# Two raw weight slots, three split-weight slots and loops written out in a two-layer decoder trunk

## The chip, the cores and the metric

The kernel runs on one core of a Trainium2 chip. The metric is the device time of one execution in microseconds (us). The program gives work to five engines: TensorE (PE: matmuls, and PEld, the loading of their weights), VectorE (DVE), ScalarE (ACT), GpSimd (POOL) and SyncE (SP, which here only issues DMAs). Each engine runs its own list of instructions in order and waits on semaphores for the others.

## The reference

Two decoder layers on x of 512 tokens by 1024 channels, all in float32. Cut to what matters here:

```python
h = rmsnorm(x, norm_g[i]);  proj = h @ w_in[i]          # 1024 x 8992, cut into the columns of three mixers
ya = forgetting_attention(...) * silu(za)               # branch A, 8 heads
yb = nsa_attention(...) * silu(zb)                      # branch B: compressed, selected and window keys
yc = differential_attention(...) * silu(zc)             # branch C, two softmax maps a head
g = sigmoid(mg)                                         # 3 x 1024 gate columns
x = x + (g0 * (ya @ w_br_a) + g1 * (yb @ w_br_b) + g2 * (yc @ w_br_c)) @ w_out[i]
x = x + sigmoid(x @ w_ple_gate[i]) * (p[i] @ w_ple[i])
```

A final RMSNorm closes the trunk.

## The kernel before, in words

Every projection is cut into **tiles** of 128 output columns by all 512 tokens: 127 tiles a layer, numbered t. A tile has 8 groups of 128 input rows (4 for the branch projections `bra`, `brb`, `brc`, 2 for `ple`). Each group is three matmuls of 128x512 (L774 to L776): the weights are split into a high part and a remainder (`w_hi`, `w_lo`), and so is the moving operand. The tiles `w1k` and `w1v` are of another form, eight matmuls of 128x256 (L787, L788).

A tile's weights go through three steps. SP loads them into a **raw slot** (`raw`, `static_load`, L624), ACT copies them rounded into `w_hi` (`hi`, L1095, two halves), DVE writes `raw - w_hi` into `w_lo` (`lo`, L1329, two halves). A raw slot is free for a new load when the `lo` of its tile is done. A split slot (`w_hi` and `w_lo`) is free when the matmuls of its tile are done. There are `RAW = 4` raw slots and `SPL = 2` split slots, so `hi(t + 2)` waits until PE has finished tile t. Two PSUM banks (`Dn`) take the tiles in turn; PE may write tile t + 2 when ACT or DVE have read the bank of tile t (the evacuation).

The first 89 tiles (up to T0) are woven into the attention of twelve units by `make_schedule`, which gives one list of `items`. Every engine walks the same list: `mm` is a group of a tile, `S` are score matmuls, `T` the transposes of the probabilities, `V` the value matmuls, `end` the end of a tile, `vt` the transposes of a value tile four to five groups after its end. At `end` of tile t, ACT and DVE evacuate tile t and split the weights of tile t + 2. `weight_halves` says which halves of the split come ahead of the evacuation and which behind it: behind it when the next tile has 8 groups, ahead of it when it is short, one and one when it is `w1k` or `w1v`, with exceptions. At the same item SP loads tile t + 6, which waits until `lo(t + 2)` has freed its slot.

After T0 the tiles are alone on PE: `brc` and `mgc` tiles in turn up to T1, eight `out` tiles up to T2, then eight pairs of a `gate` tile (8 groups) and a `ple` tile (2 groups). Of these stretches four `mgc`/`brc` pairs and all eight `out` tiles are written as hardware loops (`Fori`, two rounds each) on PE, ACT and DVE; inside them `hi` and `lo` always split 1024 columns. In a gate pair ACT does the first half of `hi` for the next gate, the `tanh` of this gate, the second half, then `hi` for the next `ple`. Layer 1 then starts with four value tiles `va`, whose first two tiles' weights are split at the end of layer 0 (L1283, L1734). In layer 1 PE also puts four transposes between a gate and its `ple` (L1041).

At the start of a layer SP issues four raw loads, then eight small parameter loads (L663; in layer 1 behind a wait for the end of layer 0), then the loads of tiles 4 and 5.

Of the kernel before, what the change touches and what calls it, by code (L numbers as in the profile page):

```python
# [32 lines left out]
P = 128  # L33
# [13 lines left out]

RAW = 4
SPL = 2
NP_ = 4  # L50
# [50 lines left out]
def weight_halves(tiles, t):  # L101

    nxt = tiles[t + 1][0] if t + 1 < len(tiles) else None
    if nxt in ("w1k", "w1v"):
        return ((), (0, 1)) if tiles[t][0] == "za" else ((0,), (1,))
    if nxt and kt(nxt) == 8 and tiles[t][0] not in ("kcb", "vcb"):
        return (), (0, 1)
    return (0, 1), ()

# [176 lines left out]
def hybrid_trunk(nc, x, p, positions, norm_g, w_in, b_forget, cmp_pe_k, cmp_w1_k, cmp_b1_k, cmp_w2_k,  # L286
# [5 lines left out]
    NM = D // P  # L292
# [6 lines left out]
    T0 = len(tiles)  # L299
# [92 lines left out]
    with ctx:  # L392
# [139 lines left out]
        def ring(L, t, slots):  # L532

            return (t + L * T3) % slots
# [66 lines left out]
        with nc.Block() as block:  # L601

            @block.sync
            def _(sp):
# [12 lines left out]
                for L in range(DEPTH):  # L617
# [44 lines left out]
                    for dst, src in small:  # L662
                        sp.dma_start(dst, src).then_inc(M["par2_ld"], 16)  # L663
                    for t in range(RAW, 6):
                        static_load(t)
                    for it in items:
                        if it[0] == "end" and tiles[it[1]][0] in ROTATED:

                            n = rots.after(it[1])
                            src = qf if tiles[it[1]][0] == "qb" else rx  # L670
                            sp.wait_ge(M["act_evac"], act_evac.after(it[1]))
                            if n > 1:
                                sp.wait_ge(M["put_s"], put_before[tiles[it[1]][:2]])
                            for a, b in ((0, 32), (32, 0), (64, 96), (96, 64)):
                                sp.dma_start(rs[a:a + 32, :], src[b:b + 32, :]).then_inc(M["sw_ld"], 16)  # L675
                        if it[0] == "end" and it[1] + 6 < T0 + 4:
                            static_load(it[1] + 6)
                        if it[0] == "put":
                            place(M, sp, it[1])
# [64 lines left out]
            def _(pe):  # L744
# [15 lines left out]
                for L in range(DEPTH):  # L760
# [231 lines left out]
                    pe.wait_ge(M["dve_evac"], DE0 + 1)  # L992
                    with pe.Fori(0, NM // 2 - 2) as i:
                        for j in range(4):
                            t = T0 + 2 + j
                            kind = ("mgc", "brc")[j % 2]
                            if kind == "mgc":
                                pe.wait_ge(M["act_evac"], i * 2 + (AE0 + j // 2))
                            else:
                                pe.wait_ge(M["dve_evac"], i * 2 + (DE0 + 2 + j // 2))  # L1000
                            for k in range(kt(kind)):
                                if k in (0, kt(kind) // 2):
                                    pe.wait_ge(M["dve_lo"], i * 8 + (2 * t + 1 + (k > 0)))
                                dense(kind, t, k)
                    for t in range(T1 - 4, T1):
# [18 lines left out]

                    with pe.Fori(0, NM // 4) as i:
                        for j in range(4):
                            t = T1 + j
                            pe.wait_ge(M["dve_evac"], i * 4 + (DE1 + j - 1))
                            for k in range(NM):
                                if k in (0, NM // 2):  # L1030
                                    pe.wait_ge(M["dve_lo"], i * 8 + (2 * t + 1 + (k > 0)))
                                if j == 0:
                                    pe.wait_ge(M["dve_merge"], k + 1)
                                dense("out", t, k)

# [39 lines left out]
            def _(act):  # L1075
# [3 lines left out]
                for L in range(DEPTH):  # L1079
                    M, raw_ld, last_layer = MM[L], raw_lds[L], L == DEPTH - 1  # L1080
                    def hi(t, i=None, k=8, parts=(0, 1)):

                        sl, n = ring(L, t, SPL), (kt(kind_of(t)) if i is None else k) * P
                        if i is None:
                            act.wait_ge(raw_ld[t % RAW], landed_at(t))
                            if t >= SPL:
                                act.wait_ge(M["pe_dense"], t - SPL + 1)
                            elif L:
                                act.wait_ge(MM[L - 1]["pe_dense"], slot_user(t, SPL) + 1)
                        else:  # L1090
                            act.wait_ge(raw_ld[t % RAW], i * 16 + landed_at(t))
                            act.wait_ge(M["pe_dense"], i * 4 + (t - SPL + 1))
# [29 lines left out]
                    for it in items:  # L1122
# [13 lines left out]
                        elif what == "end":  # L1136
                            t = it[1]
                            kind, n, s = tiles[t]
                            D = Dn[ring(L, t, 2)]
                            ahead, behind = weight_halves(tiles, t)  # L1140
                            if ahead:
                                hi(t + 2, parts=ahead)
                            if kind in ACT_EVAC:
# [34 lines left out]
                            if kind in ("w1k", "w1v") and n == 3:  # L1178
                                act.wait_ge(M["dve_evac"], dve_evac.after(t))
                                A(hth, hacc, ACT.Tanh, scale=0.5).then_inc(M["act_hid"], 1)  # L1180
                            if behind:
                                hi(t + 2, parts=behind)
                        elif what == "flat":
# [53 lines left out]
                    hi(T0 + 3)  # L1237
                    with act.Fori(0, NM // 2 - 2) as i:
                        for j in range(4):
                            t = T0 + 2 + j  # L1240
                            hi(t + 2, i)
                            if j % 2 == 0:
# [19 lines left out]
                    with act.Fori(0, NM // 4) as i:  # L1262
                        for j in range(4):
                            t = T1 + j
                            hi(t + 2, i)
                            act.wait_ge(M["dve_evac"], i * 4 + (DE1 + j + 1))
# [42 lines left out]
            def _(dve):  # L1309
                dve.wait_ge(i_const, 17)  # L1310
                for L in range(DEPTH):
# [11 lines left out]

                    def lo(t, i=None, k=8, parts=(0, 1)):
                        sl, n = ring(L, t, SPL), (kt(kind_of(t)) if i is None else k) * P
                        for h in parts:
                            half = slice(h * n // 2, (h + 1) * n // 2)
                            dve.wait_ge(M["act_hi"], 2 * t + 1 + h if i is None else i * 8 + (2 * t + 1 + h))
                            TT(w_lo[:, sl, half], raw[:, ring(L, t, RAW), half], f(w_hi[:, sl, half]), ALU.subtract).then_inc(M["dve_lo"], 1)  # L1329
# [100 lines left out]
                    for it in items:  # L1430
# [22 lines left out]
                        elif what == "end":  # L1453
                            t = it[1]
                            kind, n, s = tiles[t]
                            Db = Dn[ring(L, t, 2)]
                            ahead, behind = weight_halves(tiles, t)
                            lo(t + 2, parts=ahead)
                            if kind in DVE_EVAC:
# [36 lines left out]
                            elif kind in ("bra", "brb"):  # L1496
# [172 lines left out]
                    for n in range(2):  # L1669
# [7 lines left out]
                        TT(acc[:, n, :], acc[:, n, :], rt[:], ALU.add).then_inc(M["dve_acc"], 1)  # L1677
                    with dve.Fori(0, NM // 2 - 2) as i:
                        for j in range(4):
                            t = T0 + 2 + j  # L1680
                            lo(t + 2, i)
                            if j % 2:
# [30 lines left out]
                    with dve.Fori(0, NM // 4) as i:  # L1713
                        for j in range(4):
                            t = T1 + j
                            xm = xT[:, bass.ds(i * 4 + j, 1), :].rearrange("p a s -> p (a s)")
                            lo(t + 2, i)
                            dve.wait_ge(M["pe_dense"], i * 4 + (t + 1))
# [91 lines left out]
```

## Time and profile before

| | |
|---|---|
| median of 3 runs (lowest to highest) | 1508.64 us (1507.59 to 1510.21) |
| time of the profiled execution | 1507.86 us |
| span of its instructions | 1506.0 us |
| granted TensorE clock | 0.997 |
| busy: PE, DVE, ACT, POOL | 98%, 62%, 42%, 5% of the span |
| DMA engines busy, HBM traffic | 37.9%, 80 GB/s |

The profile is of one execution. Its own time is 1507.86 us, 0.78 us under the median of the runs; 1.9 us of it lie outside the span of the instructions. A matmul's record includes the time in the pipeline, so records of neighbouring matmuls overlap and the busy share of PE says little about what it lost; the spacing of the starts says more.

### The profile page before, as it was taken

The numbers are of one execution on the slowest core, as the hardware profiler recorded it, in microseconds if no ns is written. First come the engines' busy times: TensorE is split into PE (matmuls) and PEld (weight loads), VectorE is DVE, ScalarE is ACT, GpSimd is POOL, SyncE is SP. The second block draws the span as 40 slices with busy tenths as digits, with TensorE's granted clock in tenths as the row PEclk, the third lists the DMA queues.
The fourth block names the chain that finished last, engine by engine and source line by source line (L and its number), as shares of the span: only waits on it lengthen the run. The fifth ranks groups of instructions, "written<-read, shape, count | busy, mean of one in ns | idle before, by whom it ended". The sixth has DMA issues, their size and how long they took to land.

```text
span 1506.0 us, 22241 instructions
## 1 busy us (share of the span) xinstructions
PE 1476.4 (98%) x7765; PEld 1225.9 (81%) x7765; DVE 939.5 (62%) x2197; ACT 635.4 (42%) x1499; POOL 75.4 (5%) x79
## 2 busy tenths in 40 slices
PE   8999999999999999999999999999999999999997
PEld 6778888888888887887787887888888888878885
DVE  6866765655656676454576668655555666755544
ACT  6543434444444444343444434344344444434343
POOL 1000000000001000000100000000000010000011
PEclk9999999999999999999999999999999999999998
DMA  7324443324325553332332335423343354433232
GB/s 196 90 78 119 112 113 78 73 75 107 77 69 134 140 129 87 100 101 70 109 104 77 106 100 135 109 58 76 80 100 81 99 129 124 112 99 109 80 88 74
DMA packets 259262, 150.48 MB, mean 100 GB/s; under 512 B 47482, under 2 KB 247764, under 8 KB 259156
## 3 DMA queue, kind: packets, MB, share of 16 engines
q1 hardware_dynamic: 259156, 149.11, 37.9%
q8 instruction: 61, 1.00, 0.3%
q14 instruction: 45, 0.37, 0.1%
HBM read 118.67 MB, written 2.10 MB: 80 GB/s over the span
## 4 chain that ended last, share of the span: by engine, by line
PE 79%; DVE 8%; DMA 4%; ACT 3%; SPq 2%; issue 2%; POOL 1%; ACTq 0%; DVEq 0%
PE D L774 21%; PE D L776 20%; PE D L775 19%; PE Ob L965 7%; PE T L943 4%; DMA arena<-rcs 3%; DVE w_lo L1329 2%; PE S L930 2%; PE S L931 2%; SPq L593 1%; ACT w_hi L1095 1%; PE S L920 1%; DMA rcs<-rx 1%; SPq L675 1%; ACT probs L1207 1%
## 5 line engine op out<-in xcount | busy, mean ns | idle before, releaser
L774 PE MATMUL D<-h_hi,w_hi 128*128 128x512 f32 x1264 | 537.9, 426 | 2.7 <-DVE w_lo L1329 1.7
L776 PE MATMUL D<-h_lo,w_hi 128*128 128x512 f32 x1264 | 496.1, 392 | 0.0
L775 PE MATMUL D<-h_hi,w_lo 128*128 128x512 f32 x1264 | 494.3, 391 | 0.0
L1329 DVE TENSOR_TENSOR w_lo<-raw,w_hi 128x512 fp32r<-128x512 f32 (+2 forms) x504 | 292.9, 621 | 256.3 <-ACT w_hi L1095 255.2
L1095 ACT ACTIVATE w_hi<-raw 128x512 fp32r<-128x512 f32 (+2 forms) x504 | 263.5, 569 | 245.8 <-PE D L776 243.5
L1207 ACT ACTIVATE probs<-probs,nmax 128x128 f32<-128x128 f32 (+3 forms) x256 | 142.0, 555 | 331.6 <-DVE nmax L1580 331.5
L776 PEld LDWEIGHTS D<-h_lo,w_hi 128*128 128x128 f32 x1264 | 237.2, 188 | 53.1
L774 PEld LDWEIGHTS D<-h_hi,w_hi 128*128 128x128 f32 x1264 | 238.8, 189 | 45.7 <-issue 6.3
L775 PEld LDWEIGHTS D<-h_hi,w_lo 128*128 128x128 f32 x1264 | 239.3, 189 | 30.3 <-issue 0.5
L1580 DVE CUSTOM_DVE_ANT_0 probs<-S,maskb 128x128 f32<-128x128 f32 (+3 forms) x256 | 115.1, 487 | 25.0 <-PE S L931 12.3
L556 DVE COPY pT<-T 128x128 f32<-128x128 f32 (+3 forms) x160 | 77.6, 487 | 59.5 <-PE T L943 59.0
L943 PE MATMUL T<-ident,probs 128*128 128x128 f32 x560 | 98.3, 273 | 4.2 <-ACT probs L1207 4.2
L965 PEld LDWEIGHTS Ob<-v_b,pT 128*128 128x128 f32 x640 | 91.0, 190 | 11.5 <-issue 0.3
L943 PEld LDWEIGHTS T<-ident,probs 128*128 128x128 f32 x560 | 72.0, 140 | 30.5 <-ACT probs L1207 8.9
L774 PE MATMUL D<-y_hi,w_hi 128*128 128x512 f32 x224 | 92.1, 411 | 0.0
L776 PE MATMUL D<-y_lo,w_hi 128*128 128x512 f32 x224 | 87.6, 391 | 0.0
L729 POOL TENSOR_TENSOR rcs<-rcs,sinT 128x512 f32<-128x512 f32 x28 | 37.9, 1355 | 993.0 <-DMA rcs<-rx 621.6
L775 PE MATMUL D<-y_hi,w_lo 128*128 128x512 f32 x224 | 87.4, 390 | 0.0
L965 PE MATMUL Ob<-v_b,pT 128*128 128x64 f32 x640 | 85.1, 263 | 0.0
L965 PEld LDWEIGHTS Ob<-v_ac,pT 128*128 128x128 f32 x480 | 67.2, 190 | 8.1 <-issue 1.4
L965 PE MATMUL Ob<-v_ac,pT 128*128 128x64 f32 (+1 forms) x480 | 65.7, 267 | 0.5 <-DVE y_q L1640 0.5
L930 PE MATMUL S<-arena 128*128 128x128 f32 (+3 forms) x192 | 59.0, 319 | 1.2 <-DMA arena<-rcs 0.9
(249 smaller groups left out, 1602.4 us busy)
## 6 DMA issues: line engine op xcount, KB each, us to landing
raw<-in_w_in_dram SPq DMA_DIRECT2D x124, 512.0 KB, 3.9
arena<-rcs SPq DMA_DIRECT2D x48, 256.0 KB, 4.4
raw<-in_w_in_dram SPq DMA_DIRECT2D x32, 256.0 KB, 3.7
arena<-rcs SPq DMA_DIRECT2D x64, 128.0 KB, 2.3
raw<-in_w_out_dram SPq DMA_DIRECT2D x16, 512.0 KB, 4.0
raw<-in_w_ple_gate_dram SPq DMA_DIRECT2D x16, 512.0 KB, 4.1
rcs<-rx SPq DMA_DIRECT2D x80, 64.0 KB, 2.0
raw<-in_cmp_w_k_dram SPq DMA_DIRECT2D x8, 512.0 KB, 3.7
```

What stands on the lines that cost most here:

```text
L556: eng.tensor_copy(pT[:, k % 2, 0:n], Tr[k % 2][:, 0:n]).then_inc(M["pt_dve_s"], 1)
L729: pool.tensor_tensor(rs[:], rs[:], sinT[:], ALU.mult).then_inc(M["pool_rot"], 1)
L774: pe.matmul(o, w_hi[:, sl, cs], hi[:, k, :], start=(k == 0), stop=False)
L775: pe.matmul(o, w_lo[:, sl, cs], hi[:, k, :], start=False, stop=False)
L776: ins = pe.matmul(o, w_hi[:, sl, cs], lo[:, k, :], start=False, stop=last)
L930: pe.matmul(Sc[h][:, 0:n], qx, part(at + 2 * h)[:, 0:n], start=True, stop=False)
L943: ins = pe.transpose(Tr[k % 2][:, j * P:(j + 1) * P], src[:, j * P:(j + 1) * P], ident[:])
L965: ins = pe.matmul(Ob[:, oc], pT[:, k % 2, j * P:(j + 1) * P], vs(j), start=(j == 0), stop=(j == i))
L1095: A(w_hi[:, sl, half], raw[:, ring(L, t, RAW), half], ACT.Copy).then_inc(M["act_hi"], 1)
L1207: A(probs[:, r % NP_, 0:n], probs[:, r % NP_, 0:n], ACT.Exp, scale=-1.0, bias=nmax[:, r % 8:r % 8 + 1], accum_out=sums[:, u % 2, i, c:c + ...
L1329: TT(w_lo[:, sl, half], raw[:, ring(L, t, RAW), half], f(w_hi[:, sl, half]), ALU.subtract).then_inc(M["dve_lo"], 1)
L1580: dve.tensor_tensor_reduce(probs[:, r % NP_, 0:n], Sc[r % 2][:, 0:n], maskb[:, S - n:S], -1.0, 3.0e38, ALU.add, ALU.min, nmax[:, r % 8:r % ...
```

## The change

`RAW` goes from 4 to 2 and `SPL` from 2 to 3. `hi(t + 2)` then waits for PE to finish tile t - 1 instead of tile t. `weight_halves` is gone: at every tile's end, and at every gate, both halves of the split come ahead of the evacuation on ACT and on DVE. SP's lead goes from six tiles to four, and at a layer's start two raw loads stand ahead of the small parameter loads and two behind them. The four hardware loops are written out, because three slots don't repeat after four tiles; `hi` and `lo` lose their arguments for a loop counter, and the four-group tiles in there are split with 512 columns.

```diff
-RAW = 4
-SPL = 2
+RAW = 2
+SPL = 3
...
-                    for t in range(RAW, 6):
+                    for t in range(RAW, 4):
                         static_load(t)
...
-                        if it[0] == "end" and it[1] + 6 < T0 + 4:
-                            static_load(it[1] + 6)
+                        if it[0] == "end" and it[1] + 4 < T0 + RAW:
+                            static_load(it[1] + 4)
...
-                    with pe.Fori(0, NM // 2 - 2) as i:
+                    for i in range(NM // 2 - 2):
...
-                                dense(kind, t, k)
+                                dense(kind, t + 4 * i, k)
...
-                    def hi(t, i=None, k=8, parts=(0, 1)):
+                    def hi(t, parts=(0, 1)):
...
                             kind, n, s = tiles[t]
                             D = Dn[ring(L, t, 2)]
-                            ahead, behind = weight_halves(tiles, t)
-                            if ahead:
-                                hi(t + 2, parts=ahead)
+                            hi(t + 2)
                             if kind in ACT_EVAC:
                                 act.wait_ge(M["pe_dense"], t + 1)
...
-                            if behind:
-                                hi(t + 2, parts=behind)
...
-                        weights_ahead(t, (0,))
+                        weights_ahead(t, (0, 1))
                         act.wait_ge(M["pe_dense"], t + 1)
                         act.wait_ge(M["dve_evac"], DE2 + m - 1)
                         A(th[:, m % 2, :], Dn[ring(L, t, 2)][:], ACT.Tanh, scale=0.5).then_inc(M["act_evac"], 1)
-                        weights_ahead(t, (1,))
                         weights_ahead(t + 1, (0, 1))
...
-                            ahead, behind = weight_halves(tiles, t)
-                            lo(t + 2, parts=ahead)
+                            lo(t + 2)
                             if kind in DVE_EVAC:
                                 dve.wait_ge(M["pe_dense"], t + 1)
...
-                            lo(t + 2, parts=behind)
```

**Place one:** ACT from the last gate of layer 0 into layer 1. `th<-D` is the tanh that evacuates the gate, `w_hi<-raw` a split (here of layer 1's first two tiles, then of its third), `y_f<-D` the copy that evacuates layer 1's first value tile. Before:

```order
L1297 ACTIVATE probs<-xT 128x512
L1283 ACTIVATE w_hi<-raw 128x512
L1290 ACTIVATE th<-D 128x512
L1283 ACTIVATE w_hi<-raw 128x512 x3
L1295 ACTIVATE h_hi<-xT,par 128x512
L1297 ACTIVATE probs<-xT 128x512
L1177 ACTIVATE y_f<-D 128x512
L1095 ACTIVATE w_hi<-raw 128x512 x2
```

and with the change:

```order
L1278 ACTIVATE probs<-xT 128x512
L1265 ACTIVATE w_hi<-raw 128x512 x2
L1272 ACTIVATE th<-D 128x512
L1265 ACTIVATE w_hi<-raw 128x512 x2
L1276 ACTIVATE h_hi<-xT,par 128x512
L1278 ACTIVATE probs<-xT 128x512
L1081 ACTIVATE w_hi<-raw 128x512 x2
L1161 ACTIVATE y_f<-D 128x512
```

Both halves of the split now stand ahead of the tanh, as at the seven gates before this one, and the split of layer 1's third tile stands ahead of the first value tile's copy.

**Place two:** SP from the last loads of layer 0 into layer 1; `raw<-in_w_in_dram 128x8x128` is the load of a tile, the rows of L663 are the small loads. Before:

```order
L624 DMA raw<-in_w_ple_dram 128x2x128
L624 DMA raw<-in_w_in_dram 128x8x128 x4
L663 DMA y_f<-in_cmp_w_k_dram 128x2x64 x2
L663 DMA y_f<-in_cmp_w_v_dram 128x2x64
L663 DMA qf<-in_cmp_b_k_dram 64x256
L663 DMA pcT<-in_cmp_b_v_dram 64x256
L663 DMA bfor<-in_b_forget_dram 8x1
L663 DMA tmp<-in_diff_lam_dram 128x256
L663 DMA lconst<-in_layer_consts_dram 128x2
L624 DMA raw<-in_w_in_dram 128x8x32
```

and with the change:

```order
L614 DMA raw<-in_w_ple_dram 128x2x128
L614 DMA raw<-in_w_in_dram 128x8x128 x2
L653 DMA y_f<-in_cmp_w_k_dram 128x2x64 x2
L653 DMA y_f<-in_cmp_w_v_dram 128x2x64
L653 DMA qf<-in_cmp_b_k_dram 64x256
L653 DMA pcT<-in_cmp_b_v_dram 64x256
L653 DMA bfor<-in_b_forget_dram 8x1
L653 DMA tmp<-in_diff_lam_dram 128x256
L653 DMA lconst<-in_layer_consts_dram 128x2
L614 DMA raw<-in_w_in_dram 128x8x128 x2
```

The loads of tiles 2 and 3 now stand where the loads of tiles 4 and 5 stood, behind the small ones.

**Place three:** SP around T0 of layer 0. `y_f<-in_p_dram` loads p behind a wait for the last attention output (`dve_ysplit` 12); the rows of `in_w_in` and `in_w_br_c` after it are `mgc` and `brc` tiles. Before:

```order
L624 DMA raw<-in_w_in_dram 128x8x128 x3
L624 DMA raw<-in_w_br_c_dram 128x4x128 x2
L624 DMA raw<-in_w_in_dram 128x8x128
L624 DMA raw<-in_w_br_c_dram 128x4x128
L682 DMA y_f<-in_p_dram 128x4x256
```

and with the change:

```order
L614 DMA raw<-in_w_in_dram 128x8x128 x3
L614 DMA raw<-in_w_br_c_dram 128x4x128 x2
L672 DMA y_f<-in_p_dram 128x4x256
L614 DMA raw<-in_w_in_dram 128x8x128
L614 DMA raw<-in_w_br_c_dram 128x4x128
```

The loads of the third and fourth tile after T0 have moved behind the load of p and its wait.

## Rows read from the trace of the kernel before

**Rows 1.** The page, busy time, share of the span and instructions of PE and PEld

```profile
PE 1476.4 (98%) x7765; PEld 1225.9 (81%) x7765; DVE 939.5 (62%) x2197; ACT 635.4 (42%) x1499; POOL 75.4 (5%) x79
```

**Rows 2.** The list of waits of PE: us in total, times, longest us

```profile
PE T L943 <- ACT probs L1207: 4.2, 8, 0.7
PE D L774 <- DVE w_lo L1329: 3.6, 12, 0.7
...
PE S L930 <- DMA arena<-rcs: 0.9, 2, 0.7
...
PE D L787 <- DVE arena L1436: 0.5, 2, 0.2
```

**Rows 3.** Timeline of PE, from a ple tile into a gate, layer 0: start, us, what

```profile
715.29 0.39 PE L776 MATMUL D<-y_lo,w_hi 128*128 128x512 f32 x1
715.91 0.47 PE L774 MATMUL D<-arena,w_hi 128*128 128x512 f32 x1 [0.24 <-DVE w_lo L1329]
...
723.23 0.47 PE L774 MATMUL D<-arena,w_hi 128*128 128x512 f32 x1 [0.24 <-DVE w_lo L1329]
```

**Rows 4.** Timeline of PE over the second round's start in a hardware loop

```profile
616.61 0.39 PE L776 MATMUL D<-y_lo,w_hi 128*128 128x512 f32 x1
616.84 0.39 PE L774 MATMUL D<-h_hi,w_hi 128*128 128x512 f32 x1
...
617.97 0.39 PE L776 MATMUL D<-h_lo,w_hi 128*128 128x512 f32 x1
```

**Rows 5.** Timeline of ACT at the same gate as rows 3

```profile
714.41 0.63 ACT L1095 ACTIVATE w_hi<-raw 128x512 fp32r<-128x512 f32 x1 [1.94 <-PE D L776]
```

**Rows 6.** The list of waits of PE, 1434 to 1500 us, the gates of layer 1

```profile
PE D L774 <- DVE w_lo L1329: 0.2, 1, 0.2
```

**Rows 7.** Timeline of ACT, DVE and PE at layer 1's first softmax

```profile
801.25 1.14 ACT L1095 ACTIVATE w_hi<-raw 128x512 fp32r<-128x512 f32 x2
802.41 1.28 ACT L1207 ACT_TABLE_LOAD   x1
...
802.07 1.28 DVE L1329 TENSOR_TENSOR w_lo<-raw,w_hi 128x512 fp32r<-128x512 f32 x2
...
803.17 0.39 PE L776 MATMUL D<-h_lo,w_hi 128*128 128x512 f32 x1
804.26 0.33 PE L943 MATMUL T<-ident,probs 128*128 128x128 f32 x1 [0.70 <-ACT probs L1207]
```

**Rows 8.** Timeline of DVE, what runs just ahead of two later softmax steps

```profile
815.11 1.23 DVE L1436 TENSOR_TENSOR arena<-v_b,arena 128x1024 fp32r<-128x1024 f32 x1
...
848.35 1.28 DVE L1329 TENSOR_TENSOR w_lo<-raw,w_hi 128x512 fp32r<-128x512 f32 x2
```

**Rows 9.** Timeline of ACT, DVE and PE before layer 1's tile vwb

```profile
935.93 0.57 ACT L1159 ACTIVATE th<-D 128x512 f32<-128x512 f32 x1
936.41 1.14 ACT L1095 ACTIVATE w_hi<-raw 128x512 fp32r<-128x512 f32 x2
...
936.60 0.69 DVE L1479 SCALAR_TENSOR_TENSOR zs<-th,D 128x512 f32<-128x512 f32 x1 [0.92 <-ACT th L1159]
...
937.95 0.50 PE L774 MATMUL D<-h_hi,w_hi 128*128 128x512 f32 x1 [0.69 <-DVE w_lo L1329]
```

**Rows 10.** Timeline of ACT, PE and SP after the first value tile of each layer

```profile
22.25 0.60 ACT L1177 ACTIVATE y_f<-D 128x512 f32<-128x512 f32 x1
23.12 0.60 PE L855 MATMUL Mb<-ident,y_f 128*128 128x128 f32 x4
...
758.73 4.62 SPq L624 DMA_DIRECT2D raw<-in_w_in_dram  x4
763.46 0.60 PE L855 MATMUL Mb<-ident,y_f 128*128 128x128 f32 x4
```

**Rows 11.** The page, DMA issues: KB each, median us to landing

```profile
raw<-in_w_in_dram SPq DMA_DIRECT2D x124, 512.0 KB, 3.9
```

**Rows 12.** Instructions on the tile raw, 690 to 760 us: its loads

```profile
DMA to landing us min/median/max: 2.1/4.2/5.9
```

More of the change, by code:

```diff
@@ L98, in steps @@
     return 4 if kind in ("w1k", "w1v") else kt(kind)
[L101 to L108, printed above, removed]
 class Count:
@@ L1023, in _ @@
                         ins.then_inc(M["pe_p"], 1)
-                    with pe.Fori(0, NM // 4) as i:
+                    for i in range(NM // 4):
                         for j in range(4):
@@ L1033, in _ @@
                                     pe.wait_ge(M["dve_merge"], k + 1)
-                                dense("out", t, k)
+                                dense("out", t + 4 * i, k)
                     def xg_transpose(m):
@@ L1080, in _ @@
                     M, raw_ld, last_layer = MM[L], raw_lds[L], L == DEPTH - 1
-                    def hi(t, i=None, k=8, parts=(0, 1)):
[L1083 to L1092, printed above, removed]
+                    def hi(t, parts=(0, 1)):
+                        sl, n = ring(L, t, SPL), kt(kind_of(t)) * P
+                        act.wait_ge(raw_ld[t % RAW], landed_at(t))
+                        if t >= SPL:
+                            act.wait_ge(M["pe_dense"], t - SPL + 1)
+                        elif L:
+                            act.wait_ge(MM[L - 1]["pe_dense"], slot_user(t, SPL) + 1)
                         for h in parts:
@@ L1237, in _ @@
                     hi(T0 + 3)
-                    with act.Fori(0, NM // 2 - 2) as i:
+                    for i in range(NM // 2 - 2):
                         for j in range(4):
                             t = T0 + 2 + j
-                            hi(t + 2, i)
+                            hi(t + 2 + 4 * i)
                             if j % 2 == 0:
@@ L1261, in _ @@
                         A(y_hi[:, c, :], b[:], ACT.Copy).then_inc(M["act_p"], 1)
-                    with act.Fori(0, NM // 4) as i:
+                    for i in range(NM // 4):
                         for j in range(4):
                             t = T1 + j
-                            hi(t + 2, i)
+                            hi(t + 2 + 4 * i)
                             act.wait_ge(M["dve_evac"], i * 4 + (DE1 + j + 1))
@@ L1322, in _, with lo @@
                     TT, STT, TS, RED = dve.tensor_tensor, dve.scalar_tensor_tensor, dve.tensor_scalar, dve.tensor_reduce
-                    def lo(t, i=None, k=8, parts=(0, 1)):
-                        sl, n = ring(L, t, SPL), (kt(kind_of(t)) if i is None else k) * P
+                    def lo(t, parts=(0, 1)):
+                        sl, n = ring(L, t, SPL), kt(kind_of(t)) * P
                         for h in parts:
                             half = slice(h * n // 2, (h + 1) * n // 2)
-                            dve.wait_ge(M["act_hi"], 2 * t + 1 + h if i is None else i * 8 + (2 * t + 1 + h))
+                            dve.wait_ge(M["act_hi"], 2 * t + 1 + h)
                             TT(w_lo[:, sl, half], raw[:, ring(L, t, RAW), half], f(w_hi[:, sl, half]), ALU.subtract).then_inc(M["dve_lo"], 1)
@@ L1677, in _ @@
                         TT(acc[:, n, :], acc[:, n, :], rt[:], ALU.add).then_inc(M["dve_acc"], 1)
-                    with dve.Fori(0, NM // 2 - 2) as i:
+                    for i in range(NM // 2 - 2):
                         for j in range(4):
                             t = T0 + 2 + j
-                            lo(t + 2, i)
+                            lo(t + 2 + 4 * i)
                             if j % 2:
@@ L1712, in _ @@
                         TT(y_lo[:, c, :], b[:], f(y_hi[:, c, :]), ALU.subtract).then_inc(M["dve_p"], 1)
-                    with dve.Fori(0, NM // 4) as i:
+                    for i in range(NM // 4):
                         for j in range(4):
@@ L1716, in _ @@
                             xm = xT[:, bass.ds(i * 4 + j, 1), :].rearrange("p a s -> p (a s)")
-                            lo(t + 2, i)
+                            lo(t + 2 + 4 * i)
                             dve.wait_ge(M["pe_dense"], i * 4 + (t + 1))
```

## The prediction, made before the changed kernel had run

> **What bounds the kernel.** I read the page first: PE is busy for 98% of the span [rows 1], so nothing but PE's own list can set the end, and what the change can move is the time in which PE stands between two matmuls. The list of waits of PE says who ends these waits [rows 2]. Two releasers lead: the exponentials of the softmax on ACT (4.2 us, 8 times) and `w_lo`, the second step of the weight split on DVE (3.6 us, 12 times). Then I read the timelines around those waits. The idle time in the list is less than what a wait costs, because a matmul's record covers the pipeline behind it: undisturbed, six starts in a row lie 1.36 us apart together, 0.227 us each [rows 4], and from one gate of layer 0 to the next PE takes 7.32 us where its 30 matmuls need 6.80; so a wait listed with 0.24 us costs 0.52 [rows 3]. At the softmax 803.17 to 804.26 is 1.09 us, 0.86 above the spacing, listed with 0.70 [rows 7]. I use a wait's start-to-start cost, listed time plus about 0.16, wherever I have only the list.
>
> **The gates.** ACT starts the split for the next gate at 714.41, released by PE [rows 5]: the split slot is that of the gate which PE has just ended. Only the short `ple` tile of six matmuls hides split and subtraction, and PE waits. With three slots the slot is that of the `ple` one pair back, long done, so the split runs while the gate does. The waits go. Their count: the list's 12 hold seven in layer 0 (eight gates, the first of which follows an `out` tile), one in layer 1 [rows 6] (there four transposes between gate and `ple` hide the rest), two of 0.69 us [rows 9] and two small ones. A ninth stands at layer 1's first tile under a line of its own; I price it like the others. 9 x 0.52 = **-4.7**.
>
> **The small waits.** 3.6 - 8 x 0.24 - 2 x 0.69 leaves 0.3 us for two waits; with 0.16 each on top, **-0.6**, by the same reason.
>
> **The tile vwb, once a layer.** Here the order costs. ACT comes late to the tile's end, from a softmax. Before, the tanh runs at 935.93, DVE's product `zs` at 936.60, and the split follows [rows 9]; PE waits for the split until 937.95. Now two halves (1.14 us with their overlap, 1.04 to the next start) go first: tanh 936.97 to 937.54, product to about 938.5, and since that product frees the bank, PE starts about 938.55. Two layers x 0.6 = **+1.2**. Bound from below: 0, if ACT reaches the tile's end earlier; from above: a whole product and tanh more, 1.3 a layer.
>
> **The softmax waits.** Before the first one ACT does the split (801.25, two halves) between PE's end of the tile and the table load at 802.41, and DVE does `w_lo` at 802.07 [rows 7]. Both have waited for PE to leave a slot; now they run earlier, and the table load and the maximum move up by about 1.1 us, more than the 0.86 that PE loses. Later `w_lo` of 1.28 us stands just ahead of a softmax's maximum in the same way, at 848.35 [rows 8]; I take that for the others too, save one a layer, where the work ahead of it is another subtraction (815.11), which nothing moves. So six of eight: (4.2 + 8 x 0.16) x 6/8 = **-4.1**. Bounds: 0, if the maximum then waits for scores of PE, and -5.5.
>
> **Other waits on DVE.** PE waits twice, 0.5 us, for the split of the compressed keys' input (`D L787 <- DVE arena`) [rows 2]. `w_lo` stands ahead of it too, because its slot came free with PE's tile; it moves up: 0.5 + 2 x 0.16 = **-0.8**. The waits for key transfers (0.9 us) [rows 2] I count at nothing: transfers and weight loads share SP and the DMA engines and may gain or lose their own size.
>
> **The layer starts.** In layer 0 ACT copies the first value tile at 22.25, having come late from other work, and PE transposes it at 23.12 [rows 10]. With the split first the copy runs 1.04 later, 23.29 to 23.89: +0.8, and a restart. In layer 1 the load of tile 2, which stood in slots 3 and 4 long before, now goes out where tile 4's did, at 758.73 [rows 10], and lands 3.9 us later [rows 11], 762.63; two halves 1.04, copy 0.60: 764.27 against 763.46 in the trace, +0.8. ACT stands in that wait and DVE behind it, but their next work for PE is due later. Together **+1.8**; bounds 0 and, with a landing of 5.9 [rows 12], +3.8.
>
> **T0.** The load of the third tile after T0 now goes out when the last attention output is split. The same event lets PE into two `brc` tiles, 24 matmuls or 5.4 us. Landing 4.2 [rows 12] and the first halves of split and subtraction (about 1.2) make 5.4: hidden, with no margin. Counted at 0, bound +1.7 a layer by the 5.9 landing.
>
> **The fewer raw slots.** A load goes out at the same event as before, `lo(t + 2)`, but serves a tile two earlier. In the gate pairs, the tightest place, the cycle of a slot is landing 4.2, split and subtraction about 1.75: 5.95 us, in a pair of 6.80. Hidden by 0.85; counted at 0, and a rival below.
>
> **The loops written out.** At the second round's start PE's matmuls keep their spacing, 616.61 to 616.84 [rows 4]; the branch costs PE nothing, and I count 0. By the Trainium skill (Runtime: NRT & Kernel Launch, section Instruction fetch mechanics) a taken branch to a page outside the current window stalls the engine for a fetch, and full unrolling is preferred; by that rule the sum would fall further. The trace does not bear it out at this branch.
>
> **The sum:** -4.7 - 0.6 + 1.2 - 4.1 - 0.8 + 1.8 = -7.2 us. Against the profiled execution's own 1507.86 us that makes 1500.7. The median of the runs is 0.78 higher, 1508.64; from it I forecast **1501.4 us**.
>
> **Rivals.** *Nothing is gained (chance 0.09).* The softmax gain stays away, because the maximum waits for something else, and the order split-before-evacuation costs at more tiles than vwb: -7.2 + 4.1 = -3.1, and three more such places at 0.6 in one layer bring -1.3: 1507.3 us. For it speaks that sixteen `w1k` and `w1v` tiles are as short as the tile ahead of vwb; against it, that the list shows no wait for an evacuation among its larger entries.
>
> *Slower (0.05).* The two raw slots bind in the gate pairs. It decides from a landing of 4.2 + 0.85 = 5.05 us on; each pair is then longer by what is above it. At 5.9 us, the longest landing there [rows 12], fifteen pairs lose 0.85 each, 12.8, and the gates' -4.7 is gone: 1508.64 - 2.5 + 12.8 = 1518.9 us. For it: a gate load and a `ple` load now go out together more often. Against: the median is 4.2, and a third split slot lets a late load catch up.
>
> *Faster still (0.04).* The branches do stall, four taken ones on PE, in places that I did not look at. The nearest price is the shortest landing of a load, 2.1 us [rows 12]: 4 x 2.1 = 8.4 more, 1493.0 us. The Trainium skill's rule on branches, named above, would have it so; the row at one of the four speaks against.
>
> That the change does not do what it says I exclude by the order: the split stands ahead of the tanh and of the copies.
>
> **How the numbers follow.** The forecast has 0.82. Its bounds: without the costs at vwb and at the starts, and with no other gain, 1501.4 - 3.0 = 1498.4, a little less with the key transfers: 1497.5. Upwards half the softmax gain fails (+2.0) and the starts or T0 cost 2.5 more: 1506.0. I give 1497.5 to 1506.0, which leaves out the slower and the still faster rival and most of the first. A measurement of this kernel tells about 0.2% from no change, 3.0 us: faster means below 1505.6. Faster 0.86, same 0.09, slower 0.05.
>
> **What would show it.** In the list of waits of PE the twelve waits for `w_lo` should be gone, and the gates of layer 0 should follow each other every 6.8 us. The waits for the exponentials should fall to about two. A new wait for an evacuation of about 0.7 to 1.5 us should stand at vwb and before the first value transposes of each layer. The prediction is wrong if ACT's list shows waits for raw loads that PE then pays for, if gates stay 7.3 us apart, or if the softmax waits are still eight.

## The result, and the profile after

The changed kernel takes 1497.01 us (median of 4 runs, 1495.93 to 1498.67) against 1509.22 us for the kernel before on the same chip: ratio 0.9922, 95% interval 0.9909 to 0.9934. That is a gain of 11.8 us by the ratio and of 12.2 between the medians. The forecast was 1501.4 us, 1497.5 to 1506.0: the direction was right, but the gain is 4 to 5 us larger than the 7.2 forecast, and the time lies 0.5 us under the range. The profiled execution took 1496.63 us with a span of 1494.8.

PE's busy time on the page, against [rows 1]; it fell by less than the span, since it holds much of the waiting:

```profile
PE 1469.7 (98%) x7765; PEld 1227.9 (82%) x7765; DVE 946.6 (63%) x2197; ACT 628.0 (42%) x1499; POOL 74.7 (5%) x79
```

The list of waits of PE after (us in total, times, longest us), against [rows 2]:

```profile
PE D L764 <- DVE zs L1459: 2.7, 2, 1.4
PE Mb L845 <- ACT y_f L1161: 2.0, 2, 1.3
...
PE T L933 <- ACT probs L1189: 0.6, 2, 0.3
PE S L920 <- DMA arena<-rcs: 0.6, 1, 0.6
...
PE S L910 <- DVE arena L1455: 0.3, 1, 0.3
```

All twelve waits for `w_lo` are gone, and six of the eight for the exponentials. In their place stand waits for evacuations: `zs` (vwb, once a layer), `y_f` (the first value tile of each layer) and `arena` (a key tile's evacuation, once).

The gates, timelines of PE and ACT after (start, us, what), against [rows 3, 5]:

```profile
697.84 0.39 PE L766 MATMUL D<-y_lo,w_hi 128*128 128x512 f32 x1
698.07 0.39 PE L764 MATMUL D<-arena,w_hi 128*128 128x512 f32 x1
...
704.87 0.39 PE L764 MATMUL D<-arena,w_hi 128*128 128x512 f32 x1
...
700.94 1.14 ACT L1081 ACTIVATE w_hi<-raw 128x512 fp32r<-128x512 f32 x2
...
703.71 0.60 ACT L1272 ACTIVATE th<-D 128x512 f32<-128x512 f32 x1 [1.63 <-PE D L766]
```

From gate to gate it is now 704.87 - 698.07 = 6.80 us, where it was 7.32. ACT does the split at 700.94, in the middle of the gate, and then waits for PE only with the tanh.

The first softmax of layer 1, timelines of ACT, DVE and PE after, against [rows 7]:

```profile
795.99 1.28 ACT L1189 ACT_TABLE_LOAD   x1
797.28 0.40 ACT L1189 ACTIVATE probs<-probs,nmax 128x128 f32<-128x128 f32 x1
...
796.07 0.69 DVE L1455 SCALAR_TENSOR_TENSOR arena<-D,arena 128x512 fp32r<-128x512 f32 x1 [2.17 <-ACT arena L1148]
796.68 0.28 DVE L1559 CUSTOM_DVE_ANT_0 probs<-S,maskb 128x128 f32<-128x128 f32 x1
...
797.79 0.39 PE L766 MATMUL D<-h_lo,w_hi 128*128 128x512 f32 x1
798.02 0.27 PE L933 MATMUL T<-ident,probs 128*128 128x128 f32 x1
```

Neither the split nor the subtraction stands between the evacuation and the softmax any more; PE's step from 797.79 to 798.02 is the undisturbed 0.23 where it was 1.09.

What the order costs, timelines of ACT, DVE and PE before vwb in layer 1, against [rows 9], and of ACT, PE and SP at the start of layer 1, against [rows 10]:

```profile
927.50 1.14 ACT L1081 ACTIVATE w_hi<-raw 128x512 fp32r<-128x512 f32 x2
928.54 0.57 ACT L1143 ACTIVATE th<-D 128x512 f32<-128x512 f32 x1
...
929.36 0.68 DVE L1459 SCALAR_TENSOR_TENSOR zs<-th,D 128x512 f32<-128x512 f32 x1
...
930.19 0.47 PE L764 MATMUL D<-h_hi,w_hi 128*128 128x512 f32 x1 [1.35 <-DVE zs L1459]
...
751.39 7.93 SPq L614 DMA_DIRECT2D raw<-in_w_in_dram  x4
...
756.35 1.15 ACT L1081 ACTIVATE w_hi<-raw 128x512 fp32r<-128x512 f32 x2 [7.71 <-DMA raw<-in_w_in_dram]
757.40 0.58 ACT L1161 ACTIVATE y_f<-D 128x512 f32<-128x512 f32 x1
...
758.03 0.66 PE L845 MATMUL Mb<-ident,y_f 128*128 128x128 f32 x4 [1.28 <-ACT y_f L1161]
```

At vwb the split on ACT delays the tanh, the subtraction on DVE (928.15 to 929.44) stands ahead of the product, and PE waits 1.35 us for the bank that the product frees, where it waited 0.69 for the split. At layer 1 the load of tile 2 goes out at 751.39 (the first of the four in its row). ACT's split waits for it until 756.35, 5.0 us later, where the prediction took 3.9, and the value tile's copy stands behind the split.

A step is the time from the start of one matmul to the start of the next. Setting every step of one profile against the same step of the other gives the account (us; profiled executions, span 1506.0 to 1494.8):

| term | forecast | measured |
|---|---|---|
| gates | -4.7 | -4.6 |
| small waits for `w_lo` | -0.6 | -0.7 |
| vwb | +1.2 | +1.3 |
| softmax | -4.1 | -4.4 |
| compressed keys | -0.8 | -1.0 |
| layer starts | +1.8 | +2.1 |
| scores behind a key tile's evacuation (new) | 0 | +0.4 |
| key transfers | 0 | -1.3 |
| T0 and after | 0 | -0.9 |
| tiles after scores at 107.66 and 846.79 | 0 | -0.4 |
| the rest | 0 | -1.7 |
| sum | -7.2 | -11.2 |

The priced terms hold within 0.3 us each. The missing 4 us lie where I had counted nothing. Of the rest, 1.0 came in steps that changed by less than 0.06 each, 0.3 in the second score matmul behind three of the key transfers, and 0.3 in the last transposes. A second profile of each kernel (`before_again` and `after_again`, below) gives 11.3 us in place of 11.2.

### The profile page after: what moved, and what is told of

The parts are those of the page before. It is cut to its first block, busy times and chain, and to the rows that moved or that the text cites. A ratio compares the mean times of both kernels' runs of the same rounds, so it can differ in the third digit from the quotient of the medians.

```text
span 1494.8 us, 21863 instructions
## 1 busy us (share of the span) xinstructions
PE 1469.7 (98%) x7765; PEld 1227.9 (82%) x7765; DVE 946.6 (63%) x2197; ACT 628.0 (42%) x1499; POOL 74.7 (5%) x79
## 4 chain that ended last, share of the span: by engine, by line
PE 89%; DVE 4%; ACT 2%; issue 2%; DMA 1%; SPq 1%; POOL 0%; ACTq 0%; POOLq 0%; DVEq 0%
PE D L764 23%; PE D L766 22%; PE D L765 22%; PE Ob L955 7%; PE T L933 4%; PE S L921 2%; PE S L920 2%; PE S L910 1%; DVE w_lo L1310 1%; PE Mb L971 1%; PE Mb L845 1%; PE Ob L959 1%; DMA arena<-rcs 1%; ACT w_hi L1081 1%; PE D L777 1%
## 5 line engine op out<-in xcount | busy, mean ns | idle before, releaser
L1081 ACT ACTIVATE w_hi<-raw 128x512 fp32r<-128x512 f32 (+2 forms) x504 | 256.7, 558 | 60.7 <-DMA raw<-in_w_in_dram 44.9
L955 PEld LDWEIGHTS Ob<-v_b,pT 128*128 128x128 f32 x640 | 91.1, 191 | 11.3 <-issue 0.2
```

The costliest lines, as they stand in the source:

```text
L955: ins = pe.matmul(Ob[:, oc], pT[:, k % 2, j * P:(j + 1) * P], vs(j), start=(j == 0), stop=(j == i))
```

## The experiments

The theory from here on: the third slot frees the gates and the small waits by itself; the softmax needs the moved order as well; loops and raw slots do nothing; the key transfers gained because SP, held up less by `lo`, issues them earlier. The rivals stand with each run. Ratios are to the kernel before, on the same chip.

### Loops written out alone, and with two raw slots

`loops_only`: slots and order of before, all four loops as in the change.

```diff
-                    with pe.Fori(0, NM // 2 - 2) as i:
+                    for i in range(NM // 2 - 2):
```

> The kernel before with its four hardware loops written out and nothing else changed. My theory (the branch costs PE nothing, all of the gain is slots and order): 1509.2 us, within 1.0 of the kernel before. Rival (branches stall the engines, up to 2.1 us at each of four on PE, and writing the loops out is what gains, in part): 1500 to 1507 us.

`raw2_only` adds `-RAW = 4` `+RAW = 2` and SP's lead of four.

> The loops written out, and two raw slots with SP's lead of four in place of four slots with a lead of six; two split slots and the old order of split and evacuation. My theory (a load goes out at the same event, lo of a tile, so two raw slots cost nothing): 1509.2 us, within 1.0 of the kernel before, and ACT's waits for raw loads in the gate pairs not paid by PE. Rival (a landing of over 5 us binds in the gate pairs or at a layer's start): 1511 us or more, with waits of PE for w_lo behind them.

Measured: 1507.27 us, ratio 0.9989 (0.9979 to 0.9998), and 1507.38 us, the same ratio and interval. So two raw slots cost nothing against four, as forecast. But both are a little faster than before, and faster than the 1508.2 to 1510.2 that I had expected: the interval just misses 1. In both profiles one thing is gone at the same place in both layers: PE's step from the second `brc` tile after T0 into the first `mgc` tile is 0.29 us shorter. That is PE's entry into the first loop. My first reason was that the loops split 1024 columns even for a `brc` tile.

Another step grew by as much, in layer 1 alone: the one into the compressed keys' tile, from 0.63 to 0.92. Timelines of PE and ACT, the kernel before and then `loops_only`:

```profile
899.48 0.40 PE L776 MATMUL D<-h_lo,w_hi 128*128 128x512 f32 x1
899.97 1.16 ACT L1095 ACTIVATE w_hi<-raw 128x512 fp32r<-128x512 f32 x2 [5.22 <-PE D L776]
...
907.89 0.35 PE L787 MATMUL D<-w_hi,arena 128*128 128x256 f32 x1 [0.23 <-DVE arena L1436]
```

```profile
899.79 0.40 PE L776 MATMUL D<-h_lo,w_hi 128*128 128x512 f32 x1
900.58 1.15 ACT L1091 ACTIVATE w_hi<-raw 128x512 fp32r<-128x512 f32 x2 [5.51 <-PE D L776]
...
908.49 0.36 PE L787 MATMUL D<-w_hi,arena 128*128 128x256 f32 x1 [0.53 <-DVE arena L1432]
```

ACT starts its split 0.09 us after the end of the tile's last matmul in the kernel before, and 0.39 after it in `loops_only`. No loop stands near, and neither instruction has changed. The same 0.29 us stand in `raw2_only`, `loops_wide` and `pe_loop`; with three slots the wait is gone. Its cause stays open. So what the loops' writing out shows in the steps is 0.57 gained and 0.29 lost.

`loops_wide`: loops written out, the wide split kept.

```diff
-sl, n = ring(L, t, SPL), kt(kind_of(t)) * P
+sl, n = ring(L, t, SPL), (8 if T0 + 4 <= t < T0 + 12 or T1 + 2 <= t < T1 + 10 else kt(kind_of(t))) * P
```

> The loops written out, two split and four raw slots, old order, but in the stretches that were loops the split still takes 1024 columns at every tile, as in the loops. My theory (what writing out gained at T0, 0.29 us a layer, is the shorter split of a branch-C tile ahead of its evacuation on DVE, not the missing branch): the waits of 0.29 us at the first merge-gate matmuls after T0 are back in both layers, 1507.9 us against 1507.3 for loops_only. Rival (the branch itself): those two waits stay away.

Measured: 1507.81 us, ratio 0.9995 (0.9986 to 1.0004); the two waits stay away. That reason fell.

`pe_loop`: as `loops_only`, with PE's first loop a hardware loop again.

```diff
-                    for i in range(NM // 2 - 2):
+                    with pe.Fori(0, NM // 2 - 2) as i:
...
-                                dense(kind, t + 4 * i, k)
+                                dense(kind, t, k)
```

> The loops written out as in loops_only, save one: PE's loop over the merge-gate and branch-C pairs is a hardware loop again. Since the wide split did not bring the 0.29 us waits after T0 back, the theory is now the loop's entry: PE waits there for DVE's product, and what enters the loop stands behind that wait, so that PE starts its first matmul about 0.35 us after the product's end where it is 0.06 without the loop. Expected: the two waits of 0.28 to 0.29 us at the first merge-gate matmuls after T0 are back, about 0.6 us more than loops_only in all. Rival (ACT's or DVE's loop entry, or the scatter of executions): the first matmul still follows the product by 0.06 us.

Timelines of DVE and PE at the entry: the kernel before, `loops_only`, `pe_loop`.

```profile
599.35 0.68 DVE L1675 SCALAR_TENSOR_TENSOR qf<-th,D 128x512 f32<-128x512 f32 x1
...
600.38 0.49 PE L774 MATMUL D<-h_hi,w_hi 128*128 128x512 f32 x1 [0.27 <-DVE qf L1675]
```

```profile
599.89 0.68 DVE L1671 SCALAR_TENSOR_TENSOR qf<-th,D 128x512 f32<-128x512 f32 x1
...
600.63 0.50 PE L774 MATMUL D<-h_hi,w_hi 128*128 128x512 f32 x1
```

```profile
602.31 0.68 DVE L1671 SCALAR_TENSOR_TENSOR qf<-th,D 128x512 f32<-128x512 f32 x1
...
603.33 0.49 PE L774 MATMUL D<-h_hi,w_hi 128*128 128x512 f32 x1 [0.28 <-DVE qf L1671]
```

PE starts 0.35 us after the product's end before (600.38 - 600.03), 0.06 after it without the loop (600.63 - 600.57), and 0.34 with PE's loop back; in layer 1 the step grows by 0.28 likewise. So it comes with PE's own loop, whose entry stands behind the wait for the product (L992 of before). It costs 0.29 us a layer. What takes the time there is not shown: the set-up of the loop, the two waits against the loop counter ahead of the first matmul, or a delay like the one on ACT above, which needs no loop. By medians (1507.07 us, ratio 0.9993, 0.9984 to 1.0003) so small a thing can't be told.

### Slots alone, order alone

`slots_only`: the change, with `weight_halves` back on ACT and DVE and the gate's second half behind the tanh.

```diff
-                            hi(t + 2)
+                            ahead, behind = weight_halves(tiles, t)
+                            if ahead:
+                                hi(t + 2, parts=ahead)
...
+                            if behind:
+                                hi(t + 2, parts=behind)
```

> Slots alone: two raw and three split slots, loops written out, but the split where it was, behind the evacuation at tiles of eight groups, and the gate's second half behind the tanh. My theory (the gates and the small waits for w_lo need only the slot; the softmax, the compressed keys and the key transfers need the split to be moved ahead as well): gates -4.6, small waits -0.7, softmax and transfers 0, no cost at vwb and at the layers' starts: about 1503.9 us, 1503 to 1505, with the waits for the exponentials still at about 4 us. Rival (the slot frees the split by itself, the order in the program is without weight): 1497 us, with no waits for the exponentials.

`order_only`: the change with `RAW = 4`, `SPL = 2` and SP's lead of six.

> Order alone: four raw and two split slots as before, loops written out, but both halves of the split ahead of the evacuation at every tile and gate. My theory (the split still waits for PE's end of the tile, so the evacuation now comes about 1.1 us later everywhere): no gain at gates or softmax, the costs of vwb and the layers' starts on top, and more of them at short tiles: slower, 1511 to 1518 us. Rival (the order alone brings the softmax gain): 1504 to 1507 us.

Measured: `slots_only` 1498.13 us, ratio 0.9925 (0.9911 to 0.9938); `order_only` 1517.57 us, ratio 1.0052 (1.0038 to 1.0065). Waits of PE in `slots_only`:

```profile
PE T L943 <- ACT probs L1203: 2.5, 6, 0.7
...
PE D L774 <- DVE w_lo L1325: 1.4, 2, 0.7
```

and in `order_only`:

```profile
PE D L764 <- DVE zs L1459: 4.2, 5, 1.4
PE D L764 <- ACT th L1272: 3.4, 8, 0.4
PE T L933 <- ACT probs L1189: 2.5, 5, 0.8
PE D L764 <- DVE arena L1455: 2.0, 4, 0.7
...
PE D L764 <- ACT y_f L1161: 1.1, 2, 0.5
```

The time of `slots_only` is the rival's, and my 1503.9 us was wrong. But its list is not the rival's: the waits for the exponentials are still six, and vwb's wait for `w_lo` is there. Matmul by matmul, the third slot takes from `raw2_only` 4.5 us at the gates, 0.7 at the small waits, 1.2 at the compressed keys (0.3 of it what writing out the loops had cost there), 0.4 after the scores, and 1.5 at four softmax steps (at 111.9 us a half of the split that had already stood ahead of the evacuation no longer waits for PE). The order then takes 2.9 more at the softmax and gives back 1.3 at vwb, 2.3 at the starts and 0.4 at the key tile; with transfers, small steps and the program's first microseconds the profile ends 1.1 us earlier. The medians lie 1.1 us apart too, but each was taken beside its own runs of the kernel before, and by the ratios (0.9925 against 0.9922) the two can't be told apart. Without the slot the same order costs 10 us against `loops_only`, as my theory had it: the split waits for PE, and evacuations wait behind it. So the gain is the slot's; the order can only follow it, and is nearly a draw.

### The gates' wait put back

`gate_wait`: in the gate pairs the split waits as if there were two slots (and in the same way for layer 1's first two tiles).

```diff
-                            act.wait_ge(M["pe_dense"], t - SPL + 1)
+                            act.wait_ge(M["pe_dense"], t - (2 if t >= T2 else SPL) + 1)
```

> The change, with the old wait put back in the gate pairs alone: there the split of tile t waits until PE has ended tile t - 2, though three slots are there. My theory (the slot is what freed the gates): the nine waits of about 0.5 us come back, +4.3 to +4.7, 1501.3 to 1501.7 us; up to 0.4 more each (1505) if the tanh that now stands behind both halves becomes late as well. Rival (the gates gained by the place of the split, or by loads, not by the slot): 1497.0 us.

Measured: 1505.08 us, ratio 0.9978 (0.9969 to 0.9987): +7.9 on `after_again` on the same chip, the upper case. Its list of waits, and its timelines of ACT and PE at a gate:

```profile
PE D L764 <- ACT th L1272: 3.4, 8, 0.4
```

```profile
704.98 1.15 ACT L1081 ACTIVATE w_hi<-raw 128x512 fp32r<-128x512 f32 x2 [2.56 <-PE D L766]
706.04 0.58 ACT L1272 ACTIVATE th<-D 128x512 f32<-128x512 f32 x1
...
706.67 0.50 PE L764 MATMUL D<-arena,w_hi 128*128 128x512 f32 x1 [0.42 <-ACT th L1272]
...
714.23 0.50 PE L764 MATMUL D<-arena,w_hi 128*128 128x512 f32 x1 [0.43 <-ACT th L1272]
```

The gates are 7.56 us apart: with both halves ahead the tanh is late too, and PE waits for the bank it frees. In `slots_only`, with the old order and three slots, they are 6.80 apart. The slot is what freed the gates.

### The key transfers

`after_again` and `before_again` are the two kernels once more, unchanged. `sp_held` holds SP back:

```diff
                         if it[0] == "end" and it[1] + 4 < T0 + RAW:
+                            sp.wait_ge(M["pe_dense"], it[1] + 1)
+                            if tiles[it[1]][0] in DVE_EVAC:
+                                sp.wait_ge(M["dve_evac"], dve_evac.after(it[1]))
+                            else:
+                                sp.wait_ge(M["act_evac"], act_evac.after(it[1]))
                             static_load(it[1] + 4)
```

> The changed kernel itself once more, for a second profile of the same program and more runs of its time. Expected 1497.0 us, within 1.0. What it tells apart: if the waits for key transfers (the score matmuls behind the transfers, about 0.2 to 1.2 us at six places in the runs so far) are due to the order on SP, they stand in this profile as in the first one of the same program, within 0.1 us each; if they are the scatter of DMA landings from one execution to the next, some of the six differ by 0.3 us or more.

> The kernel before itself once more, for a second profile of the same program: 1508 to 1510 us. What scatters from one execution to the next shows as a difference between its two profiles; if the gain of 0.76 us at the score matmuls at 1291 us and of 0.31 us in the last transposes belongs to the change, both profiles of before have these waits alike, within 0.1 us; if they scatter, they differ by 0.3 us or more.

> The change, with SP made to wait for the evacuation of tile t before it loads tile t + 4 in the woven part, so that its swaps and puts behind that load go out no earlier than before. Theory A (the key transfers gained about 1.6 us because SP was released earlier): 1498.0 to 1499.0 us and the waits for transfers back to about 2 us in the list. Theory B (those waits only scatter from one execution to the next, and weights have time to spare): 1497.0 us, within 1.0.

Measured: 1497.14 us, ratio 0.9926 (0.9913 to 0.9940); 1508.00 us, 0.9997 (0.9987 to 1.0007); `sp_held` 1497.75 us, 0.9931 (0.9917 to 0.9944). The step from a tile's last matmul into score matmuls that wait for a transfer, in us from PE's timelines, at the six places (named by their time in before; 0.23 is undisturbed):

| kernel | 472 | 512 | 551 | 1211 | 1251 | 1291 |
|---|---|---|---|---|---|---|
| before | 0.43 | 0.48 | 0.51 | 0.60 | 0.45 | 1.08 |
| before_again | 0.48 | 0.45 | 0.53 | 0.61 | 0.41 | 1.38 |
| loops_only | 0.39 | 0.51 | 0.53 | 0.43 | 0.84 | 1.67 |
| raw2_only | 0.44 | 0.54 | 0.57 | 0.42 | 0.44 | 0.50 |
| pe_loop | 0.56 | 1.93 | 0.56 | 0.44 | 0.42 | 0.52 |
| slots_only | 0.23 | 0.24 | 1.17 | 0.23 | 0.56 | 0.23 |
| after | 0.23 | 0.98 | 0.23 | 0.23 | 0.30 | 0.32 |
| after_again | 0.23 | 1.10 | 0.29 | 0.23 | 0.27 | 0.23 |
| gate_wait | 0.23 | 1.07 | 0.28 | 0.23 | 0.34 | 1.25 |
| sp_held | 0.23 | 1.26 | 0.75 | 0.23 | 0.29 | 1.32 |

The sum is 3.6 us before, 2.3 after. By the expectations above, the two profiles of the kernel before do scatter (1.08 and 1.38 at 1291, and the 0.31 of the last transposes is gone in the second), while the two of the changed kernel differ by about 0.1 at most and do not show it. The kernels with one and the same program on SP do: `before`, `before_again`, `loops_only` and `pe_loop` have 0.52 to 1.67 at 1291, and 0.45 to 1.93 at 512, which comes before the first loop. So one transfer's wait scatters by more than 1 us from one execution to the next. The changed kernel and its variants `gate_wait` and `sp_held` all have 1.0 to 1.3 at 512, so that one does seem to be their own. The gains at 472 and 1211 are there in every kernel with three slots, in `sp_held` too, so they are not SP's. What SP's earlier release may be worth is 0.46 at 551 and 0.16 at 512; the 0.6 us between the medians lies within the intervals. Theory A at 1.6 us fell; whether SP's order is worth 0.6 or nothing stays open.

### The split put back at three tiles

`place_back`: the change, with the split behind the evacuation where the order had cost.

```diff
+ACT_LATE = (0, 29)
+DVE_LATE = (0, 6, 29)
...
-                            hi(t + 2)
+                            if t not in ACT_LATE:
+                                hi(t + 2)
...
+                            if t in ACT_LATE:
+                                hi(t + 2)
```

and likewise `lo(t + 2)` on DVE with `DVE_LATE`.

> The change, with the split put back behind the evacuation at the end of three tiles only, where the new order was seen to cost: tile 0 and the last branch-A gate tile ahead of vwb on ACT and DVE, tile 6 on DVE alone. My theory (those costs are the place of the split at these ends and nothing else): the layers' starts give back 0.87 and 1.45, vwb 2 x 0.67, the scores after tile 6 0.39: -4.0, 1493.0 us (1492.3 to 1494.0). Rival (the waits come back elsewhere, the softmax steps among them): 1496 us or more.

Measured: 1492.91 us (1492.64 to 1493.27), ratio 0.9898 (0.9883 to 0.9913), 4.2 us under `after_again` on the same chip. Its waits of PE:

```profile
PE D L766 <- DVE w_lo L1315: 1.4, 2, 0.7
...
PE T L935 <- ACT probs L1194: 0.6, 2, 0.3
```

The waits for `y_f`, `zs` and `arena` are gone, vwb waits 0.69 for `w_lo` as before the change, and the softmax steps keep their gain but for 0.18 us at the first. Matmul by matmul, against `after`, it is 0.87 and 1.44 at the starts, 2 x 0.67 at vwb, 0.39 at the key tile: the prices read from the profile. (Against `after_again` the starts give 0.14 and 1.67: there PE itself came later in layer 0, and the load in layer 1.) This version beats both kernels.

## Why the prediction was right, and where it was wrong

**Right.** *The gates*, *the small waits*, *vwb*, *other waits on DVE* and *the layer starts* came out within 0.3 us each, by the mechanisms given; `slots_only` and `gate_wait` show the gates, `place_back` the two costs, by experiment. One sign of being wrong, a wait of ACT for a raw load that PE then pays for, did come at layer 1's start, where the sum had priced it, and by 0.2 us at T0. *The fewer raw slots* came out at nothing: `raw2_only`. So the rival "slower" had no ground, and "nothing is gained" did not come either.

**Right in size, partly right in reason: the softmax.** I gave it to the moved order. `slots_only` has a third of it (1.5 of 4.4 us) with the old order; and the step I had left out, because it stands behind work "which nothing moves", gained 0.3 as well.

**Wrong: "the branch costs PE nothing, and I count 0".** I looked at the branch between two rounds, where PE has work queued, and not at the loop's entry, which stands behind a wait. It costs 0.29 us a layer, 0.57 in all. The list of waits before had a row for it, which [rows 2] leave out and no term of the sum prices:

```profile
PE D L774 <- DVE qf L1675: 0.5, 2, 0.3
```

The rival "faster still" had 8.4 us for branches that stall. `loops_only` gained 2.0 us by the medians (0.3 to 3.2 by the interval); its trace shows 0.57 of it at the entries, 0.29 lost at the compressed keys, and nothing at a back edge. By the Trainium skill's rule (Runtime: NRT & Kernel Launch, section Instruction fetch mechanics) a taken branch out of the current window stalls its engine. Whether the branches of these loops leave that window no run here shows.

**Wrong: the sum's zeros, and the range built on them.** This is the step that put the time outside the range: the lower end, 1497.5, was reckoned "with no other gain", and the terms at nothing made 3.9 us.

*T0* was "counted at 0, bound +1.7". Its load came just in time, as reckoned, with no margin. Timelines of ACT, DVE and PE after, layer 0:

```profile
595.11 1.77 ACT L1081 ACTIVATE w_hi<-raw 128x512 fp32r<-128x512 f32 x4 [2.04 <-DMA raw<-in_w_in_dram]
...
596.99 0.68 DVE L1654 SCALAR_TENSOR_TENSOR qf<-th,D 128x512 f32<-128x512 f32 x1
...
597.72 0.50 PE L764 MATMUL D<-h_hi,w_hi 128*128 128x512 f32 x1
```

ACT waits for the load, and DVE's product stands behind the split's subtraction; PE's step is 0.24 here and 0.43 in layer 1, 0.2 us over the undisturbed. But the same place held a gain, for which the term had no bound: with a later step of 0.11 in each layer it is 0.9 us in all, 0.57 of it the loop's entry.

*The key transfers* "I count at nothing": 1.3 us less in these two profiles, of which 0.76 stands at 1291 us and scatters between executions; how much of the 1.3 belongs to the change stays open. The step after the scores at 107.66 and 846.79 (0.4) was not seen; `slots_only` has it too, so it is the slot's. The rest, 1.7 us, came in small steps; the 0.3 of it in the last transposes is gone in the second profile of before too, and so is not the change's. Each was small, and nearly all have one sign. A likely reason, not shown, is that anything that releases DVE and ACT earlier shortens what stands behind them.

## What to carry to other kernels

A buffer that lets work run early gains by itself; moving that work ahead of an evacuation gains only where the work is ready, and costs wherever its engine comes late, so choose the place tile by tile: here the slot brought 9 us, the order about 1 in the profiles and nothing that the ratios can tell, and the order without its three costly places 4 to 5. When many waits on one engine are shortened, add a gain for the small ones to the lower end of a range. Look at a hardware loop's entry as well as at its back edge, above all where a wait stands just ahead of it.

## What the runs showed of the hardware that was not expected

PE's entry into a hardware loop behind a wait took 0.29 us more than straight code; the branch back, with work queued, took nothing. ACT, at one place in straight code, started 0.39 us after what released it in one program and 0.09 in another. The step behind a key transfer scattered from 0.52 to 1.67 us at one place under the same program on SP. And the first microseconds differ between executions of one program: in the stretch from 8 to 16 us the granted clock was listed as 1.00 in one profile of the changed kernel and 0.79 in the other (columns: stretch, length, busy time and instructions of PE, PEld, DVE, ACT, POOL, granted clock, DMA share, GB/s):

```profile
8.00:16.00 8.00, 6.72 (x30) 5.80 (x30) 7.04 (x12) 6.49 (x13) 0.00 (x0) 1.00 1.10 289
```

```profile
8.00:16.00 8.00, 5.92 (x27) 4.94 (x26) 7.21 (x12) 6.58 (x13) 0.00 (x0) 0.79 1.01 278
```

In the second, the matmuls around 15 us stand 0.43 apart for three steps instead of 0.23, as at the level of 1.2 in place of 2.4 GHz. The 1.00 of the first does not hold for all of its stretch: its transposes from 10.8 to 12.1 us start 0.21 apart, those of the second 0.11. PE had stood waiting for x until 10.6 us in the first (1.28 us) and until 10.8 us in the second (1.64 us), and in the second once more, 0.44 us, until 12.4 us, just before the slow steps. The transposes of the first value tile, at 24 us, start at the same time in both, because their wait for `y_f` takes the loss up.
